# Scale rows of the prologue: one column group of TensorE for each k-tile of a unit

**Profile.** The page is one execution under the profiler, slowest core; times in us unless marked ns, Lnnn a source line. Parts: engine busy times, 40 slices in busy tenths (PEclk is TensorE's granted clock), DMA queues, the critical chain, the costliest instruction groups (busy, mean ns, idle before and its releaser), DMA issues.

```text
span 2579.9 us, 29279 instructions
## 1 busy us (share of the span) xinstructions
PE 2511.3 (97%) x11756; PEld 2011.1 (78%) x11756; DVE 1708.4 (66%) x1355; ACT 1029.1 (40%) x975; POOL 3.0 (0%) x9
## 2 busy tenths in 40 slices
PE   7999899999999999999999999999999999999998
PEld 3567677788878888888887788788788788888887
DVE  6768687877676666767665666668766554445446
ACT  2224344454333333333444444444534333333334
POOL 0000000000000000000000000000000000000000
PEclk9999899999999999999999999999999999999999
DMA  9869685768787787778788896899687655555553
GB/s 360 322 246 355 205 298 215 271 235 313 253 309 258 274 298 285 270 261 295 248 186 213 198 197 199 231 272 320 220 291 273 242 187 194 191 184 196 185 189 130
DMA packets 266196, 636.57 MB, mean 247 GB/s; under 512 B 15984, under 2 KB 26992, under 8 KB 244720
## 3 DMA queue, kind: packets, MB, share of 16 engines
q1 hardware_dynamic: 264800, 627.35, 72.9%
q0 software_dynamic: 720, 5.24, 0.5%
q10 hardware_dynamic: 576, 2.57, 0.2%
HBM read 633.03 MB, written 2.10 MB: 246 GB/s over the span
## 4 chain that ended last, share of the span: by engine, by line
PE 86%; DVE 6%; DMA 4%; ACT 2%; issue 2%; SPq 0%; DVEq 0%; ACTq 0%
PE PS L1128 24%; PE PS L1130 23%; PE PS L1129 23%; DVE WLO L1856 2%; PE PS L1349 2%; ACT WHI L661 1%; DMA RAW<-in_fox_w_in 1%; DVE ACC L1869 1%; PE PS L1409 1%; PE PS L1285 1%; DMA RAW<-in_ada_w 1%; PE PS L1286 1%; PE PS L1287 1%; PE PS L1429 1%; PE PS L1179 1%
## 5 line engine op out<-in xcount | busy, mean ns | idle before, releaser
L1128 PE MATMUL PS<-WHI,AHI 128*128 128x512 f32 x2024 | 795.5, 393 | 11.2 <-DVE WLO L1856 9.1
L1130 PE MATMUL PS<-WHI,ALO 128*128 128x512 f32 x2024 | 788.3, 389 | 0.0
L1129 PE MATMUL PS<-WLO,AHI 128*128 128x512 f32 x2024 | 787.8, 389 | 0.0
L1856 DVE TENSOR_TENSOR WLO<-RAW,WHI 128x2048 fp32r<-128x2048 f32 (+2 forms) x217 | 492.2, 2268 | 353.0 <-ACT WHI L661 352.8
L661 ACT ACTIVATE WHI<-RAW 128x2048 fp32r<-128x2048 f32 (+2 forms) x217 | 411.9, 1898 | 728.0 <-PE PS L1130 520.1
L2446 DVE TENSOR_TENSOR WLO<-RAW,WHI 128x2048 fp32r<-128x2048 f32 x174 | 398.8, 2292 | 351.5 <-ACT WHI L971 351.5
L971 ACT ACTIVATE WHI<-RAW 128x2048 fp32r<-128x2048 f32 x174 | 333.7, 1918 | 578.0 <-PE PS L1130 559.0
L1128 PEld LDWEIGHTS PS<-WHI,AHI 128*128 128x128 f32 x2024 | 380.1, 188 | 93.9 <-DVE WLO L1856 8.0
L1130 PEld LDWEIGHTS PS<-WHI,ALO 128*128 128x128 f32 x2024 | 380.0, 188 | 79.7
L1129 PEld LDWEIGHTS PS<-WLO,AHI 128*128 128x128 f32 x2024 | 380.2, 188 | 76.6 <-issue 0.2
L1128 PE MATMUL PS<-WHI,GHI 128*128 128x512 f32 x864 | 340.8, 394 | 3.4 <-DVE WLO L1856 3.0
(11 more groups left out here) (326 smaller groups left out, 1821.6 us busy)
## 6 DMA issues: line engine op xcount, KB each, us to landing
RAW<-in_ffn_w SPq DMA_DIRECT2D x264, 1024.0 KB, 5.1
RAW<-in_ada_w SPq DMA_DIRECT2D x176, 1024.0 KB, 5.7
RAW<-in_fox_w_in SPq DMA_DIRECT2D x64, 1024.0 KB, 8.3
RAW<-in_even_w_in SPq DMA_DIRECT2D x28, 1024.0 KB, 7.1
PRO<-in_ada_w SPq DMA_DIRECT2D x16, 1024.0 KB, 11.7
RAW<-in_even_w_out SPq DMA_DIRECT2D x16, 1024.0 KB, 6.8
RAW<-in_fox_w_out SPq DMA_DIRECT2D x16, 1024.0 KB, 7.2
GROW<-in_ada_b POOLq DMA_DIRECT2D x4, 1024.0 KB, 6.2
```

The lines of the kernel that those rows point to most:

```text
L1128: mm(dst(tb), xh, whi[:, k, :], start=first and k == 0, stop=False)
L1129: mm(dst(tb), xh, wlo[:, k, :], start=False, stop=False)
L1130: ins = mm(dst(tb), xl, whi[:, k, :], start=False, stop=last and k == nk - 1)
L1856: TT(m.w_view(m.WLO, u), m.w_view(m.RAW, u), m.w_view(m.WHI, u).bitcast(F32), ALU.subtract).then_inc(m["lo_ready"].sem, 1)
```

**Starting point.**

- time, median of 3: 2584.18 us (2581.55 to 2584.9)
- profiled execution, its own time: 2581.67 us
- its span in the profile: 2579.9 us
- PE busy: 2511.3 us, 97%
- VectorE busy: 1708.4 us, 66%
- ScalarE busy: 1029.1 us, 40%
- DMA, mean over the span: 247 GB/s

**Task.**

```python
cond = jax.nn.silu(c)                                   # (1, 2048)
for i in range(DEPTH):
    mod = (cond @ ada_w[i] + ada_b[i])[:, None, :]      # ada_w[i]: (2048, 6 * 2048)
    sh1, sc1, g1, sh2, sc2, g2 = jnp.split(mod, 6, axis=-1)
    h = rmsnorm(x, norm_mix[i]) * (1.0 + sc1) + sh1     # (1, 256, 2048)
    y = nsa_mla_mixer(h, ...) if i % 2 == 0 else fox_mixer(h, ...)
    x = x + g1 * y
    h = rmsnorm(x, norm_ffn[i]) * (1.0 + sc2) + sh2
    x = x + g2 * swiglu(h, ffn_w1[i], ffn_w3[i], ffn_w2[i])
```

**Patch.** The four k-tiles of a unit no longer write one and the same row. K-tile `k` writes partitions `32k` to `32k + 31` of the bank, with its COND column repeated to 32 columns, so that each lies in a column group of its own; every group adds up over the four units. ScalarE copies all 128 partitions. The turn in `columns` multiplies them with a column that is 1 at partitions 0, 32, 64 and 96 and 0 elsewhere, which adds the four partial rows.

```diff
--- before.py
+++ after.py
@@ -40,8 +40,8 @@
                363, 512, 725, 1024, 1449, 2048, 2897]
 
 C_ID, C_UT, C_ONE, C_NEG, C_THR, C_INV, C_CM, C_CN = 0, 128, 256, 384, 512, 513, 545, 575
-C_BLK = 605
-C_ALL = 609
+C_BLK, C_LEAD = 605, 609
+C_ALL = 610
 
 V_C, V_MIX, V_FFN, V_QN, V_KVN, V_FQ, V_FK, V_PK = 0, 16, 48, 80, 84, 88, 89, 90
 V_PV, V_ADA, V_RB, V_RBS, V_GB, V_FB = 122, 154, 346, 354, 362, 386
@@ -64,6 +64,7 @@
         c[:, C_CM + 15 * tb:C_CM + 15 * tb + 15] = seen
         c[:, C_CN + 15 * tb:C_CN + 15 * tb + 15] = np.where(seen, 0.0, NEG)
     c[:, C_BLK:C_BLK + 4] = i[:, None] // 32 == np.arange(4)[None, :]
+    c[:, C_LEAD] = i % 32 == 0
     return c
 
 
@@ -268,7 +269,7 @@
         self.DG = self.L[:, 0, 0, 0:256].rearrange("p (b t) -> p b t", b=2)
         self.DGF = self.L[:, 0, 0, 0:256]
         self.RSP = G[:, 1024:1280]
-        self.ROW = self.L[0:1, 1].rearrange("p a b -> p (a b)")[:, 0:512]
+        self.ROWS = self.L[:, 1].rearrange("p a b -> p (a b)")[:, 0:512]
         self.PART = self.RS[:, 2, 4:6]
         self.CUMT, self.FZ, self.FE, self.FL = (self.TF[0:16, i, :] for i in range(4))
         self.GK = self.TF[0:88, 0, :]
@@ -780,7 +781,7 @@
 
         def row_kept(g):
             wait("row_used", ("row", g))
-            m["row_kept"].tick(A(m.ROW, m.PS[0:1, 6, :], ACT.Copy), g)
+            m["row_kept"].tick(A(m.ROWS, m.PS[:, 6, :], ACT.Copy), g)
 
         def opened(g):
             wait("gs_ready", ("open", g))
@@ -1346,7 +1347,8 @@
                 wait("row_kept", g - 1)
             for k in range(4):
                 kt = u.kt + k
-                ins = mm(m.PS[0:1, 6, :], m.COND[:, kt:kt + 1], m.RAW[:, u.s % RING, 512 * k:512 * k + 512], start=kt == 0, stop=kt == KT - 1)
+                ins = mm(m.PS[32 * k:32 * k + 32, 6, :], m.COND[:, kt:kt + 1].to_broadcast([P, 32]), m.RAW[:, u.s % RING, 512 * k:512 * k + 512],
+                         start=i == 0, stop=i == 3)
             m["row_used"].tick(ins, ("ada", u.n))
             if i == 3:
                 m["row_used"].noted["row", g] = m["row_used"].value
@@ -1357,7 +1359,7 @@
             if g:
                 wait("bias_kept", 2 * g - 1)
             for j in range(4):
-                mm(m.PS[:, 7, 4 * g + j:4 * g + j + 1], m.ROW[:, P * j:P * j + P], m.ONE[0:1, 0:1], start=True, stop=True)
+                mm(m.PS[:, 7, 4 * g + j:4 * g + j + 1], m.ROWS[:, P * j:P * j + P], m.CON[:, C_LEAD:C_LEAD + 1], start=True, stop=True)
             wait("shift_step", ("sum", g))
             for j in range(4):
                 at = 512 * g + P * j
```

**After the run.** New time over old: 0.9951, so close to no change.

| | before | after |
|---|---|---|
| time, median of 7 | 2582.76 us | 2569.52 us |
| ratio, 95% interval | | 0.9951 (0.9938 to 0.9963) |
| profiled execution, its own time | 2581.67 us | 2571.42 us |
| its span | 2579.9 us | 2569.6 us |

The change takes 13.2 us, or 0.5%, off the time, with an interval of 10 to 16 us. The line of the scale rows is now L1350, and the opening products are L1286 to L1288.

What follows compares the result with a forecast made beforehand. The prediction took PE to set the prologue's pace by a small margin: of 29 or 14.5 us of PE time saved, some 15 us could arrive before the DMA limits; it took 13 us, giving 2571 us, range 2565 to 2583.

Steps and rivals of the forecast that it cites:

- PE sets the pace from 34 us on: Prologue, first 156 us: the chain hangs on the DMA until 34 us, then on PE, ahead by a small margin.
- Eight records 0.44 us apart become 0.9 us, or 2.2 us if records start in order and only neighbours overlap: One scale unit's four products in PE: 3.52 us falls to about 0.9 us, or 2.2 us with five steps left.
- 11 x 2.6 = 29 us of PE time: About eleven of the twelve units behind 34 us are on the chain; saving 2.6 us each frees 29 us.
- Some 15 us can arrive before the DMA is the wall: From 34 to 156 us: loads at 387 GB/s need 77 us of 90, so the DMA limits the gain to some 15 us.
- where PE waits, its clock may dip, which eats part: Where PE now waits for data in the prologue, a lower clock may eat part of the gain; no size given.
- Each unit lets the array empty, 2587 us: Strongest opposing case: column groups still run one after another, and emptying the array costs 0.15 us 22 times, giving 2587 us.

**Why the prediction was right in the time and wrong in the wall.**

The kernel went from 2582.76 to 2569.52 us, 13.2 us; 13 us and 2571 us were forecast. **The main cause**: the four k-tiles of a scale unit now work in PE at the same time, and PE's own time set the pace of the prologue. A unit fell from 3.59 to 1.06 us. With all four k-tiles put back into one column group, and the rest of the change left in, a unit takes 3.62 us and the kernel 2582.74 us, which is the time before (ratio 0.9993, 0.9984 to 1.0003).

**"PE sets the pace from 34 us on": right for the groups.** With the shift's VectorE work and loads both cut to a quarter, the kernel before the change still took 37.9 us for each group of 512 channels; it gained 7.5 us, all at the start, before PE had its data. Another reading, that PE had held slots of the ring too long and so starved the loads, is out by the same run.

**"Eight records 0.44 us apart become 0.9 us, or 2.2 us if records start in order and only neighbours overlap": the first.** The measured step to the next product is 0.99 us at the full clock. Two column groups gave 1.91 us for a unit, one 3.62 us: the time goes nearly as one over the number of groups. The Trainium skill, "TensorE: Matmul & The Clock Gate", section "Measured speedup vs the span model", states 2.38 times for three column tiles. This case's trace has 3.62 to 1.06 us, 3.4 times for four in f32, which agrees in kind.

**"11 x 2.6 = 29 us of PE time": right. "Some 15 us can arrive before the DMA is the wall": this step failed.** Eleven units saved 2.53 us each, 27.8 us. The prediction compared the loads at 387 GB/s, 77 us of 90, with VectorE's busy time, 68 us of 90, and took the larger for the next limit; from its own figures that leaves 17 us over 121 us, not 15. But with three of VectorE's four shift products left out and every load kept, the kernel took 2558.76 us, 24 us below the kernel before, so the loads let through far more than 15 us. That 13 us were forecast and 13.2 measured is in good part luck: the limit that gave the number was not the one that held.

**What held instead, first: VectorE's order.** VectorE works through one list in order. In the changed kernel it stood idle for 3.85 us until PE had finished an opening unit and ScalarE had rounded the next weights; then it ran without a gap from 57 to 77 us, and PE waited 2.55 us for the end of the shift in each of the groups 1 and 2. With the shift's loads cut to a quarter the groups stay at 32.0 and 33.0 us (32.4 and 33.2 with all loads) and the wait stays at 2.55 us. With three of VectorE's four shift products left out the wait is gone and they fall to 30.4 and 30.6 us, and with the loads cut as well to 28.8 and 30.0 us. Most of this last step goes with a higher granted clock in the first group (0.94 against 0.89); 0.5 us in the second is what is left for the loads.

**Second: "where PE waits, its clock may dip, which eats part": seen, and not small, though the sum gave it no figure.** After the 2.55 us in which PE waited for the shift, eight small products that take 1.05 us at the full clock took 1.86 us, the next scale unit 1.93 instead of 1.06 us, and the opening products behind it started 0.43 us apart instead of 0.23; that stretch is on the chain. From the first opening product to the hand-over to the last weight units, the granted clock was 0.98 over 108.5 us before and 0.87 over 97.1 us after. That is 2 us of PE time lost before and 13 us after, an estimate that is too high where PE stood idle at the low clock. The Trainium skill, "TensorE: Matmul & The Clock Gate", section "HAM oscillation — how this bites in real kernels", describes PE falling back to the lower clock at waits for data; the trace agrees as far as these rows go.

The account of that stretch is then: 27.8 us saved in PE, 11.4 us arrived (108.5 to 97.1 us). The 16.4 us between are some 10 us of clock, 5.1 us of waiting for the shift, 2.6 us more of waiting for ScalarE's copy of the row (three times 1.55 instead of 0.68 us) and 0.9 us more at the hand-over. They add up to 19, as part of the waiting falls into the low clock and is counted twice. At the hand-over the changed kernel was 12.0 us ahead (143.89 instead of 155.88 us), and that was kept to the end within the spread of the runs: the profiled spans differ by 10.3 us, the medians by 13.2.

With two column groups, where a unit takes 1.91 us, the groups of channels were as long (32.1 and 33.7 us) as with four. There the clock was 0.95 and 0.90 instead of 0.89 and 0.85 and the wait for the shift 0.85 us instead of 2.55: shorter units bought more waiting and a lower clock. No run held the clock up with all else unchanged, so its share is an estimate.

**"Each unit lets the array empty, 2587 us": did not happen.** The step from a unit's first product to the next product, 0.99 us, has no room for it. The Trainium skill, "TensorEngine Tiling (Array Packing)", section "Key Properties", says that a change of tiling mode drains TensorE; here 0.11 us shows at the way out (the second product behind a unit starts after 0.34 instead of 0.23 us), and the same 0.11 us stood there before the change. On the way in, the fourth unit starts 0.32 us after the product ahead of it, before and after. So the column groups add nothing that these rows show.

**What to carry to other kernels.**

Products with one output row, many in succession, are worth spreading over column groups wherever PE sets the pace; here two groups already brought everything (2568.86 us, against 2569.52 us with four). To size what arrives, give each engine's list in order with the wait that starts it, and not its busy share: in the changed kernel PE waited for VectorE, busy for 80 of 97 us, and not for the DMA, busy at 0.98. Where the relieved engine is PE, give its clock a term of its own: the granted clock of the stretch fell from 0.98 to 0.87. When several limits lie near each other, leave out one engine's work at a time, and read the length of a repeated group and its clock in each run; the total alone mixes in the start, which was worth 6 to 8 us in the three runs with fewer loads.

**What the runs showed of the hardware.**

- f32 products of 512 columns with 128 rows and 32 output columns overlap almost fully in different column groups. A unit of four takes 3.62, 1.91 and 1.06 us in one, two and four groups at the full clock, and 1.94 us in four groups at the half clock.
- A record's own duration says nothing of this: at best it is 590 ns before and 592 ns with one, two and four column groups. Only the span of the eight, or the start of what follows, shows the overlap.
- PE's clock fell to half of full speed where it waited 1.55 and then 2.55 us, with 1.05 us of work between: like products took 1.86 instead of 1.05 us, the next unit 1.93 instead of 1.06 us, and products of 128x512 started 0.43 instead of 0.23 us apart up to 82.8 us.
- The DMA share read 0.89 to 1.05 at 322 to 387 GB/s and was not the limit at 0.93 to 1.04 in the changed kernel: with a quarter of the shift's loads it fell to 0.7, and the groups kept their length.
